# Last pair's tokens from SBUF, combined tokens split in two steps, low parts of the gate tiles on one engine

## What was changed

The last pair's tokens of three of the seven products are read from the tiles in SBUF in which they were made, and are no longer stored and loaded; the remaining three late stores wait for 22 steps of the down-projection in place of 11. The load of `gain_post`, which shares its place with such a tile, moves behind step 33. The combined tokens' high and low parts are made in two steps, the first three token tiles and then the last. In block 3 of the up-projection VectorE makes the weight's low part and the gated product behind the sum that it made them ahead of. At the gates VectorE makes all eight low parts; one tile moves from the last key to each gate step; and the third decay table is loaded behind the first four token tiles, not ahead of them.

```diff
-H_TILES = {("k", 7): (0, 1, 2, 3), ("gate", 0): (4,), ("gate", 1): (5,), ("gate", 2): (6,), ("gate", 3): (7,)}
+H_TILES = {("k", 7): (0, 1, 2), ("gate", 0): (3,), ("gate", 1): (4,), ("gate", 2): (5,), ("gate", 3): (6, 7)}
-LATE_STORES = 11
+LATE_STORES = 2 * KD
+def last_pair_kept(n):
+    return n in (KD - 1, 2 * KD - 1, 3 * KD - 1)
# raw_loads
-    return 1 + (product not in (6, 7)) + 2 * difference_made(s - DOWN0)
+    return (not last_pair_kept(s - DOWN0)) + (product not in (6, 7)) + 2 * difference_made(s - DOWN0)
+        FIRST_TILES, LAST_TILE = slice(0, (TH - 1) * P), slice((TH - 1) * P, HALF)
+        def tokens_of(n):
+            if not last_pair_kept(n):
+                return raw_of(DOWN0 + n)[:, 0:HALF]
+            return {KD - 1: conv[0][:, 0, HALF:], 2 * KD - 1: conv[1][:, 1, 0:HALF], 3 * KD - 1: conv[0][:, 1, HALF:]}[n]
+        def wait_last_tokens(eng, n):
+            if n == KD - 1:
+                eng.wait_ge(mult_done, FT - 1)
+            elif last_pair_kept(n):
+                eng.wait_ge(sums_made, sums_by(TOKEN_SUMS_STEP - 1) + 1)
# SyncE, load_step
-                sp.dma_start(raw[:, first_half], tokens).then_inc(full, 16)
+                if not last_pair_kept(n):
+                    sp.dma_start(raw[:, first_half], tokens).then_inc(full, 16)
# GpSimd, store_gated
+                if i == FT - 2:
+                    return
                 if i % 2 == 0:
                     pool.dma_start(g_scr[i][:, half1], src[:, half1]).then_inc(g_stored[0], 16)
-                    if i == FT - 2:
-                        return
...
                     pool.wait_ge(slice_done, DOWN0 + LATE_STORES)
-                    pool.dma_start(sum_scr[2][j], odd[:, half0]).then_inc(sums_stored, 16)
                     pool.dma_start(sum_scr[4][j], odd[:, half1]).then_inc(sums_stored, 16)
-                    pool.dma_start(sum_scr[3][j], even[:, half1]).then_inc(g_stored[0], 16)
                     pool.dma_start(g_scr[i], src).then_inc(g_stored[1], 16)
                     pool.dma_start(sum_scr[1][j], even[:, half0]).then_inc(g_stored[1], 16)
# GpSimd, loads ahead of the norms
+            pool.wait_ge(slice_done, DOWN0 + 3 * KD)
             pool.dma_start(gain_post[:, :], row(norm_gain[0, 3])).then_inc(gain_in, 16)
-            pool.wait_ge(slice_done, DOWN0 + 3 * KD)
             pool.dma_start(gain_pre[:, :], row(norm_gain[1, 0])).then_inc(gain_in, 16)
# GpSimd, layer two
-                if step == "scores" and j < HEADS - 1:
+                if step == "scores" and j < HEADS - 1 and j != 1:
                     load_decay(j + 1)
...
                         if t == TH:
+                            load_decay(2)
                             pool.wait_ge(slice_done, SLICE_OF[step, j] + 1)
                             pool.wait_ge(own_done, 1)
                         pool.dma_start(h_f[:, t, :], h_scr[t]).then_inc(x_in[t], 16)
-                for t in H_TILES.get((step, j), ()):
-                    if t % 2:
-                        pool.wait_ge(h_hi_done, t + 1)
-                        tt(h_lo[:, t, :], h_f[:, t, :], f32(h_hi[:, t, :]), ALU.subtract).then_inc(h_split_pool, 1)
# TensorE, mix_tokens
-                        pe.wait_ge(h_split_pool if t % 2 else h_split_dve, t // 2 + 1)
+                        pe.wait_ge(h_split_dve, t + 1)
# ScalarE, high_step
+                wait_last_tokens(act, n)
                 if product in (1, 6, 7):
-                    run(hi[:, 0:HALF], raw[:, 0:HALF], ACT.Copy)
+                    run(hi[:, 0:HALF], tokens_of(n), ACT.Copy)
# ScalarE, combined tokens
-            def high_tokens(n):
-                run(T_HI[n][:, :, :], T_F[n][:, :, :], ACT.Copy).then_inc(t_hi_done, 1)
+            def high_tokens(n, part):
+                run(T_HI[n][:, :, part], T_F[n][:, :, part], ACT.Copy).then_inc(t_hi_done, 1)
+            act.wait_ge(t_sum, TH - 1)
+            for n in (T2, T3, T1, T4):
+                high_tokens(n, FIRST_TILES)
             act.wait_ge(t_sum, TH)
-            high_tokens(T2)
-            high_tokens(T3)
-            high_tokens(T1)
-            high_tokens(T4)
+            for n in (T2, T3, T1, T4):
+                high_tokens(n, LAST_TILE)
# VectorE, low_step
+                wait_last_tokens(dve, n)
-                    tt(lo[:, 0:HALF], raw[:, 0:HALF], f32(hi[:, 0:HALF]), ALU.subtract)
+                    tt(lo[:, 0:HALF], tokens_of(n), f32(hi[:, 0:HALF]), ALU.subtract)
# VectorE, low_tokens
                 dve.wait_ge(t_hi_done, count)
-                tt(T_LO[n][:, :, :], T_F[n][:, :, :], f32(T_HI[n][:, :, :]), ALU.subtract).then_inc(t_split, 1)
+                tt(T_LO[n][:, :, FIRST_TILES], T_F[n][:, :, FIRST_TILES], f32(T_HI[n][:, :, FIRST_TILES]), ALU.subtract)
+                dve.wait_ge(t_hi_done, 4 + count)
+                tt(T_LO[n][:, :, LAST_TILE], T_F[n][:, :, LAST_TILE], f32(T_HI[n][:, :, LAST_TILE]),
+                   ALU.subtract).then_inc(t_split, 1)
# VectorE, up-projection
-                if CLASSIC < i < FT - 1:
+                if CLASSIC + 1 < i < FT - 1:
                     split_w(2 * i + 2)
...
-                if i > CLASSIC:
+                if i > CLASSIC + 1:
                     make_gated(i - 1)
                 wait_product(dve, i, MADE7)
                 wait_quad(dve, i, GOT_T)
                 tt(u_t[:, 1, HALF:], ps[:, quad_bank(i, 2), :], base, ALU.add).then_inc(quad_done, 1)
+                if i == CLASSIC + 1:
+                    split_w(2 * i + 2)
+                    make_gated(i - 1)
# VectorE, layer two
                 for t in H_TILES.get((step, j), ()):
-                    if t % 2 == 0:
-                        dve.wait_ge(h_hi_done, t + 1)
-                        tt(h_lo[:, t, :], h_f[:, t, :], f32(h_hi[:, t, :]), ALU.subtract).then_inc(h_split_dve, 1)
+                    dve.wait_ge(h_hi_done, t + 1)
+                    tt(h_lo[:, t, :], h_f[:, t, :], f32(h_hi[:, t, :]), ALU.subtract).then_inc(h_split_dve, 1)
```

More of the change, by code:

```diff
@@ L501, in hybrid_trunk @@
         EVEN_STORES, ODD_STORES = 5 * 16, 3 * 16
-        ALL_EVEN, ALL_ODD = EVEN_STORES * (KD - 1) + 2 * 16, ODD_STORES * (KD - 1) + 2 * 16
+        ALL_EVEN, ALL_ODD = EVEN_STORES * (KD - 1), ODD_STORES * (KD - 1) + 2 * 16
+        ALL_SUMS = 32 * (KD - 1) + 16
         PRODUCTS = 6
@@ L698, in load_step @@
                           3: sum_scr[4][k]}[product]
-                if product == 1:
-                    sp.wait_ge(g_stored[0], EVEN_STORES * k + (64 if k < KD - 1 else 16))
+                if last_pair_kept(n):
+                    pass
+                elif product == 1:
+                    sp.wait_ge(g_stored[0], EVEN_STORES * k + 64)
                 elif product == 6:
-                    sp.wait_ge(sums_stored, 32 * k + (16 if k < KD - 1 else 32))
+                    sp.wait_ge(sums_stored, 32 * k + 16)
                 elif product == 7:
-                    sp.wait_ge(g_stored[0], EVEN_STORES * (k + 1) if k < KD - 1 else ALL_EVEN)
+                    sp.wait_ge(g_stored[0], EVEN_STORES * (k + 1))
                 elif product in (5, 4, 2):
@@ L707, in load_step @@
                 else:
-                    sp.wait_ge(sums_stored, 32 * k + 32)
-                sp.dma_start(raw[:, first_half], tokens).then_inc(full, 16)
+                    sp.wait_ge(sums_stored, 32 * k + 32 if k < KD - 1 else ALL_SUMS)
+                if not last_pair_kept(n):
+                    sp.dma_start(raw[:, first_half], tokens).then_inc(full, 16)
                 if n == 0:
@@ L880, in _ @@
             pool.wait_ge(g_stored[1], ALL_ODD)
-            pool.wait_ge(sums_stored, 32 * KD)
+            pool.wait_ge(sums_stored, ALL_SUMS)
             for q in x_stored:
```

## The program it belongs to

```python
def conv_glu(h, w_up, conv_w, conv_b, w_down):
    s = h.shape[1]
    u = h @ w_up                                  # 1024 x 1024 times 1024 x 5632
    up = jnp.pad(u, ((0, 0), (CONV_WIDTH - 1, 0), (0, 0)))
    c = conv_b
    for tap in range(CONV_WIDTH):
        c = c + up[:, tap:tap + s] * conv_w[tap]
    gate, val = jnp.split(c, 2, axis=-1)
    return (jax.nn.silu(gate) * val) @ w_down     # 1024 x 2816 times 2816 x 1024

def reference(x, ...):
    for layer in range(DEPTH):                    # 2 layers
        gains = norm_gain[layer]
        h = rms_norm(x, gains[0])
        if layer % N_MIXERS == 0:
            m = pool_mixer(h, ...)
        else:
            m = retention(h, positions, ...)      # 4 heads, chunks of 128
        x = x + rms_norm(m, gains[1])
        h = rms_norm(x, gains[2])
        f = conv_glu(h, ...)
        x = x + rms_norm(f, gains[3])
    return x
```

## Baseline

| | before |
|---|---|
| median of 3 runs | 1125.9 us (1125.01 to 1185.35) |
| profiled execution, its own time | 1125.06 us |
| span of the slowest core in the profile | 1123.2 us (cores 1109.2 to 1123.2) |
| TensorE busy | 1093.6 us (97%) |
| VectorE busy | 761.6 us (68%) |
| ScalarE busy | 479.2 us (43%) |
| GpSimd busy | 309.5 us (28%) |
| granted TensorE clock, mean of each core | 0.992 to 0.996 |
| moved by DMA | 197.41 MB, mean 176 GB/s |

### Profiler output for the unedited kernel

How to read it: one execution, slowest core, us unless ns; L and a number is a source line. 1 busy time by engine, 2 the same in 40 slices (tenths; PEclk the granted TensorE clock), 3 DMA queues, 4 the chain that set the end, 5 groups by cost and what they waited for, 6 DMA issues and landing times.

```text
span 1123.2 us, 15762 instructions; the slowest of 8 cores (1109.2 to 1123.2 us)
## 1 busy us (share of the span) xinstructions
PE 1093.6 (97%) x6260; PEld 955.8 (85%) x6260; DVE 761.6 (68%) x958; ACT 479.2 (43%) x716; POOL 309.5 (28%) x333
## 2 busy tenths in 40 slices
PE   8999999999999999999899999999998999999998
PEld 6898778888888888887688888898888999999996
DVE  2799888989899898877666678983444201424367
ACT  3973444444444444434443347662116211124365
POOL 1459336644456355110000003110014000301220
PEclk9999999999999999999999999999999999999999
DMA  8631265555654745457858866853319526978891
GB/s 203 231 129 39 85 154 121 151 127 150 134 144 108 172 110 161 101 126 219 245 162 234 268 206 189 257 193 113 123 51 311 176 73 221 334 257 272 297 307 75
DMA packets 70328, 197.41 MB, mean 176 GB/s; under 512 B 8235, under 2 KB 9643, under 8 KB 70254
## 3 DMA queue, kind: packets, MB, share of 16 engines
q1 hardware_dynamic: 51454, 140.52, 39.7%
q0 software_dynamic: 18800, 55.88, 19.0%
HBM read 159.93 MB, written 41.68 MB: 179 GB/s over the span
## 4 chain that ended last, share of the span: by engine, by line
PE 75%; DVE 9%; DMA 6%; POOL 4%; ACT 3%; issue 1%; SPq 0%; DVEq 0%; POOLq 0%; ACTq 0%
PE ps L979 18%; PE ps L981 18%; PE ps L980 18%; PE ps L1261 15%; DMA w_raw<-in_weights 3%; DMA w_corner<-in_weights 2%; DVE ring_lo L1856 2%; DMA h_f<-h_scratch 1%; PE ps L1038 1%; PE ps L1303 1%; DVE conv L1965 1%; PE ps L1015 1%; PE ps L1070 1%; DVE t_lo L1986 1%; POOL t_f L772 1%
## 5 line engine op out<-in xcount | busy, mean ns | idle before, releaser
L979 PE MATMUL ps<-a_hi,w_hi 128*128 128x512 f32 (+1 forms) x416 | 149.6, 360 | 0.1
L980 PE MATMUL ps<-a_lo,w_hi 128*128 128x512 f32 (+1 forms) x416 | 148.3, 356 | 0.0
L981 PE MATMUL ps<-a_hi,w_lo 128*128 128x512 f32 (+1 forms) x416 | 148.3, 356 | 0.0
L979 PE MATMUL ps<-ring_hi 128*128 128x512 f32 x308 | 122.1, 396 | 8.1 <-DVE ring_lo L1854 7.4
L980 PE MATMUL ps<-ring_lo,ring_hi 128*128 128x512 f32 x308 | 120.9, 393 | 0.0
L981 PE MATMUL ps<-ring_hi,ring_lo 128*128 128x512 f32 x308 | 120.8, 392 | 0.0
L1965 DVE SCALAR_TENSOR_TENSOR conv<-u_t,cols,conv 128x1023 f32<-128x1023 f32 x80 | 103.4, 1292 | 18.8 <-ACT conv L1546 17.2
L979 PE MATMUL ps<-t_hi,sum_hi 128*128 128x512 f32 x240 | 93.5, 389 | 0.9 <-DVE t_lo L1986 0.9
L981 PE MATMUL ps<-t_hi,sum_lo 128*128 128x512 f32 x240 | 93.4, 389 | 0.0
L980 PE MATMUL ps<-t_lo,sum_hi 128*128 128x512 f32 x240 | 93.4, 389 | 0.0
L979 PEld LDWEIGHTS ps<-a_hi,w_hi 128*128 128x128 f32 x416 | 78.6, 189 | 11.6 <-issue 0.3
(11 more groups left out here) (318 smaller groups left out, 2570.8 us busy)
## 6 DMA issues: line engine op xcount, KB each, us to landing
w_raw<-in_weights SPq DMA_DIRECT2D x94, 512.0 KB, 4.8
raw_more<-in_weights SPq DMA_DIRECT2D x48, 512.0 KB, 6.6
sum_scratch<-conv POOLq DMA_DIRECT2D x64, 256.0 KB, 4.1
w_own<-in_weights SPq DMA_DIRECT2D x32, 512.0 KB, 7.2
w_raw<-sum_scratch SPq DMA_DIRECT2D x44, 256.0 KB, 3.7
w_raw<-in_weights SPq DMA_DIRECT2D x44, 256.0 KB, 4.6
w_raw<-g_scratch SPq DMA_DIRECT2D x33, 256.0 KB, 3.7
g_scratch<-conv POOLq DMA_DIRECT2D x11, 512.0 KB, 5.6
```

The costliest lines, as they stand in the source:

```text
L979: mm(dst, lhs[0], rhs[0], start=start, stop=False, skip_group_check=more)
L980: mm(dst, lhs[0], rhs[1], start=False, stop=False, skip_group_check=more)
L981: return mm(dst, lhs[1], rhs[0], start=False, stop=stop, skip_group_check=more)
```

## Forecast, written ahead of the run

It took TensorE, busy 97% of the span, to bound the kernel. Shorter gaps, 3.6 + 4.5 + 1.0 = 9.1 us off 1125.9 us, gave 1116.8 us, between 1113.5 and 1121 us.

## Timing with the edit

Slower: a run takes 1.0% more time than it did.

The changed kernel took a median of 1137.16 us in four runs (1133.18 to 1255.57), against 1149.06 us for the kernel before in four (1125.01 to 1185.35). The comparison leaves out runs that were disturbed on one die only, and so sets the changed kernel's 1137.22 and 1137.1 us against 1125.9 and 1125.01 us; its ratio is 1.0104, interval [1.0061, 1.0147]: 1.0% slower, where 9.1 us less was forecast. In both of those runs of the changed kernel cores of both dies had a lowered clock (four cores in the first, all eight in the second). The two other runs of the kernel before took 1172.21 and 1185.35 us; their clocks are not known.

The account below looks back on a forecast made before the run.

Parts of the forecast that it names:

- four of them: TensorE gaps: two in the first up-projection, one in the down-projection, one at the gates; 9.1 us back in all.
- the way to end slower: Delayed stores and token reloads hold up the next product's loads, VectorE's low parts the mixing: about 1131 us; over 2% slower 0.02.
- The early loads of corner blocks: Down-projection: the chain's other corner loads land in 4.5 to 6.9 us and leave gaps of at most about 1.3 us.
- the last pair: Down-projection: two late stores and three token loads go, the other stores move eleven steps later; 4.5 of 4.93 us back.
- The tokens' term: First layer's up-projection: the gaps of 0.94 us (tokens' low part) and 2.68 us (sum) both go, 3.6 us.
- The gates' term: Gates: of TensorE's 2.92 us wait for ScalarE only about 1 us comes back, as eight token splits remain.

Follow-up runs that it names:

- first measurement: The whole change against the kernel before, four runs each: median 1137.16 us against 1149.06 us, ratio 1.0104.
- third measurement: The whole change, unedited, measured again beside the kernel before: 1112.11 us in 6 runs against 1128.8 us in 11, ratio 0.9848.
- second measurement: The whole change, unedited, beside the kernel before on the same chip: 1112.89 us in 6 runs against 1127.73 us in 29, ratio 0.9868.

## Review

### Why the prediction was wrong

**The step that failed: it priced waits alone and took the clock as given.** The prediction said that TensorE, busy 97% of the time, could gain only from shorter gaps, and summed four of them to 9.1 us off 1125.9 us. The measured ratio of 1.0104 came from the speed of the products themselves. In the profiled execution the granted clock of four of the eight cores fell to 0.81 between 930 and 940 us and stayed there until 1090 to 1095 us. That is neither of TensorE's two levels, 2.4 and 1.2 GHz (1.00 and 0.50 in the rows): all four read 0.81 from 940 to 1085 us. In 40 us such a core did 302 products where it does 360 at full clock, and the slowest core, core 7, took 1135.4 us where the same program took 1108.5 us on core 7 at full clock in a later measurement. Each of the first four runs of the changed kernel had at least one pair of cores lowered.

**The kernel before meets the fall too.** In two later measurements the changed kernel took 1112.9 us (ratio 0.9868, interval [0.9829, 0.9908]) and 1112.1 us (0.9848, [0.9828, 0.9867]), with a lowered pair of cores in 2 of 12 runs; the kernel before had one in 9 of 40. So the loss of 1.0% is that of the lowered clock: at full clock the same code is the faster one. What sets the fall off stays open. On core 7 it came some 10 us behind a dip to half clock, but core 3 fell without that dip, and cores 1 and 4 had the dip (0.66 in 5 us) and kept 1.00 behind it. Whether the change makes the fall likelier is not settled either: the gates' part put alone into the kernel before had a lowered pair in 7 of 11 runs, and that the first four runs of the whole change all met it is not explained.

**The new waits that were named as the way to end slower cost nothing that shows.** The prediction feared that the delayed stores would hold up the next product's loads, and VectorE's eight low parts the mixing. With the last pair's part alone TensorE waited 0.2 to 0.3 us in the products behind the delayed stores; with the whole change it waited longer on two of 24 profiled cores, 1.3 and 2.1 us, but it did so too where the stores were not delayed (up to 2.2 us). With the gates' part alone its wait at the gates was 1.0 us on every core, and it waited for none of VectorE's eight low parts at the mixing. The early loads of corner blocks in the down-projection were taken too lightly, though: that they leave gaps of at most 1.3 us held on most cores, but the slowest core of the first measurement waited 2.38 us behind a load of 7.57 us.

**At full clock the forecast was too small: 14 us, not 9.1.** Runs with every core at 0.98 or more had a median of 1112.4 us, against 1126.7 us before on the same chip (in the third measurement 1111.9 against 1128.5 us, 16.6 us less); the forecast was 1116.8. By parts, each put alone into the kernel before, such runs gave 7.3 us for the last pair (forecast 4.5), 4.3 for the gates (forecast 1.0; only four runs, 1120.35 to 1128.5 us), and 1.7 for the combined tokens made in two steps (forecast 3.6), 13.3 in all. Of the three only the last pair's ratio is clear of noise, 0.9932 with an interval of [0.9907, 0.9957]. The waits alone don't make up the whole: on core 3 of the third measurement the ring's (those for the down-projection's low parts) were 2.9 us in place of 8.1, the gates' 1.0 in place of 2.9, the tokens' and the sum's 2.0 in place of 3.6, in sum 8.7 us. The mis-sized term is the price of a wait, which left out the half clock behind it. Around the down-projection's longest wait, core 3 of the kernel before:

```profile
555.00:560.00 5.00, 0.77 (x4) 0.31 (x2) 1.85 (x4) 1.15 (x2) 0.00 (x0) 0.91 0.63 177
560.00:565.00 5.00, 4.29 (x10) 3.42 (x11) 4.87 (x9) 2.52 (x5) 0.00 (x0) 0.50 0.63 176
565.00:570.00 5.00, 5.00 (x21) 4.05 (x21) 4.30 (x7) 2.36 (x4) 0.00 (x0) 0.91 0.39 113
```

and core 3 with the whole change, in its second measurement:

```profile
555.00:560.00 5.00, 5.00 (x23) 4.13 (x22) 5.00 (x9) 2.29 (x4) 0.00 (x0) 1.00 0.29 97
560.00:565.00 5.00, 5.00 (x24) 4.13 (x23) 2.97 (x6) 2.31 (x4) 0.00 (x0) 1.00 0.56 165
565.00:570.00 5.00, 5.00 (x24) 4.14 (x23) 2.15 (x4) 2.31 (x4) 0.59 (x1) 1.00 0.35 93
```

Behind the wait of 4.93 us the clock stood at 0.50, the 1.2 GHz level. Counted over the 15 us as one stretch, 34 products ran where 68 run at full clock (the rows count a product that crosses their border twice). At 0.226 us each (443 in 100 us at full clock), 34 products are 7.7 us, not 4.93. The Trainium skill, "TensorE: Matmul & The Clock Gate", section "The HAM clock gate (the "warmup" mystery)", tells that TensorE's clock is at half rate by default and that activity releases it. This trace agrees, with 0.50 behind that wait. The two other long waits of that core had a price of the same kind: the clock was 0.66 from 155 to 160 us, behind the sum's wait, and 0.66 from 865 to 870 us, behind the gates', and 1.00 in both stretches with the whole change.

**The tokens' term came out on one core by luck.** The prediction took back both gaps at the up-projection's start whole, 3.6 us. The first went, but of the sum's 2.7 us TensorE still waited 2.2 us on core 3 of the second measurement, and 1.9 to 2.7 us on the cores of the three profiles, in two pieces. That core still ran 430 products against 414 from 100 to 200 us, 3.6 us at the price above: the half clock that went made up for the wait that stayed. The slowest core of a run gained less, 1.7 us by the median with this part alone; why is not shown.

**The gates' term had the wrong holder of the wait.** The prediction read one core, whose wait was 2.92 us, and expected ScalarE's eight splits of the token tiles to keep most of it. Over the eight cores the wait was 1.1 to 3.9 us, and it became 1.0 us on nearly all. What stays, 1.0 us, follows the splits on the chain of waits: two of them, 1.89 us, run right ahead of the last gate. The rest was the landing of the tiles. ScalarE had sat idle for them 0.6 to 4.4 us on the five cores whose wait was above 1.1 us, and on none of the eight with the gates' part alone. (The slowest tile of the core read took 13.9 us to land, not 12.12.) For the late stores the mechanism fits, in one profiled execution of each kernel: with fewer transfers around the corner loads the 4.93 us wait went. But with the three remaining stores put back to step 11 the kernel took 1113.43 us, about 1 us more, which the intervals do not resolve, so the transfers taken away matter more than the place of the rest.

### What to carry to other kernels

When TensorE bounds the kernel, read the granted clock of every core and stretch beside its waits: a wait can cost more than its length in the half clock behind it, here 7.7 us for 4.93. Before a loss of 1% is put down to the change, compare cores at the same clock, and count how often the kernel before meets the lower one. And read a wait on every core before pricing it: here the cores without late tiles waited 1.1 us, which is about what stayed.

### What the runs showed of the hardware

The clock fell in pairs: cores 0 and 1, 2 and 3, 4 and 5, or 6 and 7 were always lowered together, one to four pairs in a run. Many lowered cores had a mean of about 0.97, like the four profiled in the first measurement, which held 0.81 for about 160 us. Others had 0.82 to 0.96, with spans of up to 1254 us (once in the gates' part alone, 1255.44 us, and once in the whole change, 1255.57 us), so the length or the depth of the fall differs from run to run; no trace of a run below 0.96 was kept to tell which. The kernel before met both, at 1137.75 and at 1233.54 us.

A wait of one length is not always followed by the half clock. In the profile of the kernel before TensorE waited 2.7 us for the sum on every core; from 155 to 160 us the clock was then 0.66 to 0.73 on six of the cores and 1.00 on cores 0 and 4. The waits of at most 1.5 us that the whole change left there were followed by it on none of 24 cores.
